# Recurrent tiles in thirds, attended products in a bank of their own, A S added to G v, first inverse level by 32x32 blocks

**Trace summary.** How to read it: one execution, slowest core, us unless ns; L and a number is a source line. 1 busy time by engine, 2 the same in 40 slices (tenths; PEclk the granted TensorE clock), 3 DMA queues, 4 the chain that set the end, 5 groups by cost and what they waited for, 6 DMA issues and landing times.

```text
span 1920.4 us, 31359 instructions
## 1 busy us (share of the span) xinstructions
PE 1845.5 (96%) x12463; PEld 1759.1 (92%) x12463; DVE 1041.3 (54%) x1297; ACT 477.7 (25%) x829; POOL 497.8 (26%) x302
## 2 busy tenths in 40 slices
PE   5999999999999979999989899999999999999998
PEld 5999999888999978888878899999999999999998
DVE  5977514777569846667768665454445544400000
ACT  4222224444321124444521222122221222100000
POOL 2222222222224310011112232322332233343322
PEclk9999999999999989999999899999999999999999
DMA  4122231344675693355454243333333222473221
GB/s 176 66 88 74 81 90 45 124 143 153 202 207 169 191 268 84 99 150 139 130 168 158 85 164 113 110 131 110 110 110 127 90 95 77 160 294 105 78 88 48
DMA packets 172495, 244.72 MB, mean 127 GB/s; under 512 B 60112, under 2 KB 129408, under 8 KB 171392
## 3 DMA queue, kind: packets, MB, share of 16 engines
q1 hardware_dynamic: 124744, 150.90, 25.2%
q10 hardware_dynamic: 47656, 92.46, 14.0%
HBM read 173.26 MB, written 88.87 MB: 136 GB/s over the span
## 4 chain that ended last, share of the span: by engine, by line
PE 84%; DVE 9%; issue 2%; DMA 2%; SPq 2%; ACT 1%; ACTq 0%; DVEq 0%
PE bank L2032 53%; PE bank L2573 13%; PE bank L2116 4%; PE bank L2138 2%; PE bank L2301 2%; PE bank L2492 1%; PE bank L2283 1%; PE bank L2052 1%; DVE gq L1621 1%; DVE nsum L1361 1%; PE bank L2184 1%; PE bank L2389 1%; DVE ob L1668 1%; PE bank L2249 1%; DVE qrt L1380 1%
## 5 line engine op out<-in xcount | busy, mean ns | idle before, releaser
L2032 PE MATMUL bank<-ahi,whi 128*128 128x344 f32 x1776 | 574.9, 324 | 0.7 <-ACT vst L868 0.6
L2032 PE MATMUL bank<-ahi,wlo 128*128 128x344 f32 x1776 | 568.1, 320 | 0.0
L2032 PE MATMUL bank<-alo,whi 128*128 128x344 f32 x1776 | 567.5, 320 | 0.0
L734 POOL TENSOR_SCALAR whi<-wraw 128x1024 fp32r<-128x1024 f32 x130 | 151.1, 1162 | 1159.9 <-PE bank L2032 811.5
L2032 PEld LDWEIGHTS bank<-ahi,whi 128*128 128x128 f32 x1776 | 334.3, 188 | 10.8 <-issue 8.4
L2032 PEld LDWEIGHTS bank<-alo,whi 128*128 128x128 f32 x1776 | 334.2, 188 | 1.5 <-issue 1.4
L2032 PEld LDWEIGHTS bank<-ahi,wlo 128*128 128x128 f32 x1776 | 334.2, 188 | 0.0
L736 POOL TENSOR_TENSOR wlo<-wraw,whi 128x1024 fp32r<-128x1024 f32 x130 | 319.9, 2461 | 10.8
L1958 DVE TENSOR_TENSOR ug<-bank,nrs 128x344 f32<-128x344 f32 x132 | 68.0, 516 | 231.0 <-PE bank L2032 230.0
L2573 PE MATMUL bank<-hhi,whi 128*128 128x344 f32 x528 | 168.2, 320 | 1.7 <-DVE yst L2015 1.1
L2573 PE MATMUL bank<-hhi,wlo 128*128 128x344 f32 x528 | 168.0, 319 | 0.0
(11 more groups left out here) (332 smaller groups left out, 3037.5 us busy)
## 6 DMA issues: line engine op xcount, KB each, us to landing
wraw<-in_wst SPq DMA_DIRECT2D x136, 512.0 KB, 3.5
hloT<-hlo_st ACTq DMA_DIRECT2D x22, 516.0 KB, 2.8
hlo<-hloT ACTq DMA_DIRECT2D x22, 516.0 KB, 9.8
gT<-stage ACTq DMA_DIRECT2D x16, 516.0 KB, 3.6
nq<-nqs SPq DMA_DIRECT2D x16, 512.0 KB, 3.4
nq<-nq SPq DMA_DIRECT2D x16, 512.0 KB, 4.6
out_qkT<-stage ACTq DMA_DIRECT2D x12, 516.0 KB, 2.9
gring<-gT ACTq DMA_DIRECT2D x12, 516.0 KB, 4.0
```

Source lines behind the costliest of these rows:

```text
L734: nc.gpsimd.tensor_scalar(whi[:, s], wraw[:, s], 1.0, 0.0, ALU.mult, ALU.add).then_inc(sem("w_hi"), 1)
L2032: last = pe.matmul(out[:, 0:PC], wpart[a][:, s, k], by[b][:, k, n * PC:(n + 1) * PC], start=(k == 0 and (a, b) == (0, 0)), stop=(k == KD - ...
```

**Starting point.**

- median of 3 runs: 1927.76 us (1921.32 to 1929.58)
- the profiled execution, time / span: 1922.29 us / 1920.4 us
- TensorE busy: 1845.5 us (96%)
- VectorE busy: 1041.3 us (54%)
- ScalarE busy: 477.7 us (25%)
- GpSimd busy: 497.8 us (26%)
- chain that ended last, TensorE / VectorE: 84% / 9%

**Reference program.**

```python
scores = jnp.einsum('brnqhd,brnkhd->brnhqk', qb, kb) * (dh ** -0.5)
scores = jnp.where(mask[None, None, :, None], scores, -jnp.inf)
lse = jax.nn.logsumexp(scores, axis=-1)
o = jnp.einsum('brnhqk,brnkhd->brnqhd', jnp.exp(scores - lse[..., None]), vb)
...
def step(S, inp):
    r_t, w_t, k_t, v_t, na_t, nb_t = inp
    sa = jnp.einsum('bhij,bhj->bhi', S, na_t)
    S = S * w_t[:, :, None, :] + sa[..., None] * nb_t[:, :, None, :] + v_t[..., None] * k_t[:, :, None, :]
    return S, jnp.einsum('bhij,bhj->bhi', S, r_t)

S, ys = lax.scan(step, wkv0.astype(f32), seq)
mean = jnp.mean(y, axis=-1, keepdims=True)
var = jnp.mean(jnp.square(y - mean), axis=-1, keepdims=True)
yn = ((y - mean) * lax.rsqrt(var + GN_EPS)).reshape(b, t, RWKV_WIDTH) * gn_g + gn_b
```

**Modification.** The first inverse level uses 32-wide blocks: the diagonal blocks are copied to `ti` and `tt` by GpSimd, and only the blocks below or above the diagonal are formed and copied in. P1 and the turn of A are gone; A S is accumulated into the bank of G v, and u = T (A S + G v). Attended products go to bank 3, and the scores of a unit wait for the copies of the turned weights of the unit before (`a_pt_cur`, `a_pt_prev`) instead of for its copied-out product. The steps of a tile are put in a new order on all engines; the first crossing of the next tile and the turn of its v are issued at the end of a tile (`begun`). The core of the diff:

```diff
 @block.sync: load_inverse(i)
-                    sp.wait_ge(sem("mm_x1"), 2 * i)
-                    sp.wait_ge(sem("tt_ready1"), 2 * i - 1)
+                    sp.wait_ge(sem("mm_x"), i)
+                    sp.wait_ge(sem("mm_join"), 3 * i)
+                    sp.wait_ge(sem("t_copied"), 2 * i)
...
 @block.gpsimd
+            def diagonal_blocks(i):
+                pool.wait_ge(sem("tb_loaded"), 16 * 8 * (i + 1))
+                if i:
+                    pool.wait_ge(sem("mm_x"), i)
+                else:
+                    pool.wait_ge(sem("u_dve"), U_DVE.index("z_out") + 1)
+                nc.gpsimd.tensor_copy(ti[:], tb[0][:]).then_inc(sem("t_copied"), 1)
+                if i:
+                    pool.wait_ge(sem("pe_tile"), step("mm_u", i - 1))
+                pool.wait_ge(sem("t_copied"), 2 * i + 1)
+                nc.gpsimd.tensor_copy(tt[:], tb[1][:]).then_inc(sem("t_copied"), 1)
+            for i in range(3):
+                diagonal_blocks(i)
+                pool.wait_ge(sem("t_copied"), 2 * i + 2)
             for u in range(8, 8 * G):
+                if u % 3 == 0 and u // 3 > 2 and u // 3 < NT:
+                    pool.wait_ge(sem("qz_ready"), 2 * (u - 8))
+                    diagonal_blocks(u // 3)
+                    pool.wait_ge(sem("t_copied"), 2 * (u // 3) + 2)
                 side_by_side(u)
...
 @block.scalar: turned(i, n) and the copy of P1
-                dst, b = ((vtm, 2), (atm, 3), (btm, 6), (ktm, 6))[n]
+                dst, b = ((vtm, 2), (btm, 6), (ktm, 6))[n]
-                nc.scalar.activation(p1[:], bank[2][:].rearrange("p (c t) -> p c t", c=4), ACT.Copy)\
-                    .then_inc(sem("act_tile"), 1)
...
 @block.vector
+            def crossed_blocks(i):
+                dve.wait_ge(sem("mm_join"), 3 * i + 1)
+                for first, second in pairs_of:
+                    src = bank[4][second, 0:RH * BL].rearrange("p (h x) -> p h x", h=RH)
+                    nc.vector.tensor_copy(xx[second, :, HD:HD + BL], src).then_inc(sem("join_ready"), 1)
+            def joined_blocks(i):
+                dve.wait_ge(sem("t_copied"), 2 * i + 1)
+                dve.wait_ge(sem("mm_join"), 3 * i + 2)
+                for first, second in pairs_of:
+                    src = bank[2][second, 0:RH * BL].rearrange("p (h x) -> p h x", h=RH)
+                    nc.vector.tensor_copy(ti[second, :, first], src).then_inc(sem("join_ready"), 1)
+                dve.wait_ge(sem("t_copied"), 2 * i + 2)
+                dve.wait_ge(sem("mm_join"), 3 * i + 3)
+                for q, (first, second) in enumerate(pairs_of):
+                    src = bank[2][0:BL].rearrange("p (h q x) -> p h q x", h=RH, q=2)[:, :, q]
+                    nc.vector.tensor_copy(tt[first, :, second], src).then_inc(sem("join_ready"), 1)
...
             def rwkv(i, before=True):      # vector, the new order
+                attend(scores, i, 0); centred(i - 1); joined_blocks(i); attend(attended, i - 1, 2)
+                masked(i, 0); crossed(i); attend(turned_weights, i, 0); scaled_state(i); joined(i)
+                attend(scores, i, 1); attend(attended, i, 0); masked(i, 1); inverse_deviation(i - 1, 0)
+                attend(turned_weights, i, 1); inverse_deviation(i - 1, 1)
+                attend(scores, i, 2); attend(attended, i, 1); normed(i - 1); finished(i - 1)
+                state(i); attend(turned_weights, i, 2); crossed_blocks(i + 1)
...
 @block.tensor
-                    pe.wait_ge(sem("a_out"), u)            # scores
-                    pe.wait_ge(sem("a_masked"), 2 * u)
+                    pe.wait_ge(sem("a_pt_cur"), u)
+                    pe.wait_ge(sem("a_pt_prev"), u)
+                b = 3 if u < 8 * G - 1 else 0              # attended
+                if u:
+                    pe.wait_ge(sem("a_out"), u)
+            def crossed_blocks(i):
+                for h in range(RH):
+                    for first, second in pairs_of:
+                        last = pe.matmul(bank[4][second, h * BL:(h + 1) * BL], nq[0][:, h, second], tb[0][:, h, first],
+                                         start=True, stop=True)
+                last.then_inc(sem("mm_join"), 1)
+            def joined_blocks(i):
+                pe.wait_ge(sem("turned"), 3 * i + 1)
+                pe.wait_ge(sem("join_ready"), 6 * i + 2)
+                for h in range(RH):
+                    for first, second in pairs_of:
+                        last = pe.matmul(bank[2][second, h * BL:(h + 1) * BL], tb[1][:, h, second], xx[:, h, HD:HD + BL],
+                                         start=True, stop=True)
+                last.then_inc(sem("mm_join"), 1)
+                for h in range(RH):
+                    out = bank[2][0:BL, h * HD:(h + 1) * HD].rearrange("p (q x) -> p q x", q=2)
+                    both = tb[1][:, h].rearrange("p (q b x) -> p q b x", q=2, b=2)[:, :, 1]
+                    last = pe.matmul(out, xx[:, h, HD:HD + BL], both, start=True, stop=True)
+                last.then_inc(sem("mm_join"), 1)
...
             def rwkv(i, before=True):      # tensor, the new order
+                attend(scores, i, 0); attend(attended, i - 1, 2); mean(i - 1); joined_blocks(i)
+                turn(bank[6], bt); key_products(i, 0); crossed(i); attend(turned_weights, i, 0)
+                variance(i - 1); joined(i); attend(scores, i, 1); attend(attended, i, 0)
+                key_products(i, 1); turn(bank[6], kt)
+                for c in range(4):
+                    pe.matmul(bank[2][:, c * P:(c + 1) * P], ar[:, c, 0], sm[:, c], start=(c == 0), stop=False,
+                              skip_group_check=True)
+                for h in range(RH):
+                    last = pe.matmul(bank[2][:, h * HD:(h + 1) * HD], gq[:, slot(h), 0], vtm[:, h * HD:(h + 1) * HD],
+                                     start=False, stop=(h == RH - 1), skip_group_check=True)
+                attend(turned_weights, i, 1)
+                for h in range(RH):
+                    last = pe.matmul(bank[4][:, h * HD:(h + 1) * HD], tt[:, h], gv[:, h * HD:(h + 1) * HD],
+                                     start=(h == 0), stop=(h == RH - 1), skip_group_check=True)
+                attend(scores, i, 2); attend(attended, i, 1)
                 ...                        # r S, G v, the state and y, as before
                 attend(turned_weights, i, 2)
+                if i + 1 < NT:
+                    begun(i + 1)           # crossed_blocks(i + 1), turn(bank[2], vt)
```

More of the change, by code:

```diff
@@ L126 @@
 STEPS = (
-    ("p1_ready", "gv_ready", "u_ready", "y_ready", "y_squared", "y_dev"),
+    ("gv_ready", "u_ready", "y_ready", "y_squared", "y_dev"),
     ("sm_ready", "s_sum", "s_ready"),
-    ("mm_p1", "mm_gv", "mm_u", "mm_s", "mm_y"),
+    ("mm_gv", "mm_u", "mm_s", "mm_y"),
     ("mm_mean", "mm_var"),
@@ L147, in by_chunk @@
     return order
-ZEROED = ("sums", "shifts", "blocks", "blocks_turned", "state", "scaled", "history")
+ZEROED = ("sums", "shifts", "blocks", "blocks_turned", "crossed", "state", "scaled", "history")
 SLOT = {
@@ L281, in program @@
         xx = mb.put("xx", [P, RH, P])
-        p1 = mb.put("p1", [P, 4, P])
         yv = mb.put("yv", [P, 4, P])
@@ L323, in program @@
         mb = Map(nc, big)
+        mb.at += rup(RW * 4)
         vtm = mb.put("vtm", [P, RW])
-        atm = mb.put("atm", [P, RW])
         btm = mb.put("btm", [P, RW])
@@ L346, in program @@
         tb = [mb.put(f"tb{a}", [P, RH, P]) for a in range(2)]
+        pairs_of = [(slice(2 * BL * q, 2 * BL * q + BL), slice(2 * BL * q + BL, 2 * BL * (q + 1))) for q in range(2)]
         yc = mb.put("yc", [P, 4, P])
@@ L1043, in turned @@
             def turned(i, n):
-                dst, b = ((vtm, 2), (atm, 3), (btm, 6), (ktm, 6))[n]
-                act.wait_ge(sem("mm_turn"), 4 * i + n + 1)
+                dst, b = ((vtm, 2), (btm, 6), (ktm, 6))[n]
+                act.wait_ge(sem("mm_turn"), 3 * i + n + 1)
                 nc.scalar.activation(dst[:], bank[b][:], ACT.Copy).then_inc(sem("turned"), 1)
@@ L1103, in rwkv @@
                 turned(i, 0)
-                turned(i, 1)
                 attend(weighed, i, 0)
@@ L1108, in rwkv @@
                     attend(store, i - 1, 2)
+                turned(i, 1)
                 attend(turned_weights, i, 0)
-                turned(i, 2)
-                turned(i, 3)
                 if before:
                     deviation(i - 1)
+                attend(weighed, i, 1)
                 attend(store, i, 0)
-                attend(weighed, i, 1)
-                act.wait_ge(sem("pe_tile"), step("mm_p1", i))
-                nc.scalar.activation(p1[:], bank[2][:].rearrange("p (c t) -> p c t", c=4), ACT.Copy)\
-                    .then_inc(sem("act_tile"), 1)
+                turned(i, 2)
+                act.wait_ge(sem("pe_tile"), step("mm_gv", i))
+                nc.scalar.activation(gv[:], bank[2][:], ACT.Copy).then_inc(sem("act_tile"), 1)
                 attend(turned_weights, i, 1)
```

(126 more changed lines are left out.)

**Predicted.** TensorE was taken to bound the eight recurrent tiles: net 3.3 to 3.7 us a tile, 26 to 30 us in all, less 4 us for new waits, leaves about 24 us, so 1904 us, range 1893 to 1921.

**After the run.** Change in run time: -1.1%.

The kernel now takes 1902.75 us (median of 4 runs, 1900.86 to 1909.9), against 1927.59 us (4 runs, 1921.32 to 1929.58) before: ratio 0.9888, 95% interval 0.9851 to 0.9925.

The account below looks back on a forecast made before the run.

Parts of the forecast that it names:

- about 3 us less for each tile: Recurrent tiles: net 3.3 to 3.7 us of TensorE work saved a tile, less about 0.5 us for new waits.
- TensorE sets the length of a tile: Recurrent tiles: TensorE is the limit, busy 33.50 of 34.50 us; other engines' savings only shorten waits of about 1 us.
- The turn of the a rows and A T cost 1.5 us a tile: TensorE work removed in each tile: the turn, half of 0.88 us, and the product A T, 1.09 us.
- A pass of a 32-wide block costs 40 to 45 ns: First inverse level: 80 added small passes at 40 to 45 ns take 3.2 to 3.6 us, replacing 5.35 us.
- Three attention units in series take 25.4 us: Attention in each tile: 8.45 us a unit, three in series 25.4 us, below the new tile of about 30 us.
- About 0.5 us a tile for new waits behind VectorE's small copies and GpSimd's diagonal copies, 4 us: Recurrent tiles: allowance for new waits behind these copies, taken off the gain, leaving about 24 us.
- The stretch that the forecast went by, 716 to 967 us: The part of the run taken as the eight recurrent tiles on which the change acts.
- The strongest way to be slower: First inverse level: 64-wide prices save only 1.5 us, copy chain adds 3 us waiting a tile; near 1940 us; slower 0.08.

**Why the forecast time was right, and which of its steps were not.**

The forecast was 1904 us and the kernel takes 1902.75 us, but two errors of opposite sign met in that number, so that it was hit so closely is in part luck: the forecast has about 3 us less for each tile, the six later tiles became 5.7 us shorter each (34.0 / 6), and a wait that the forecast does not have took a good part of that back. The main cause of the gain is that each tile has 4.9 us less work for TensorE (busy 33.48 to 28.54 us, mean of six tiles), on a stretch where TensorE is all but never idle. Some half of what the tiles won also needed the attended products' bank of their own and the order that it allows. Against this stands a wait of 37.20 us in the first tile, which the change brought in.

- *TensorE sets the length of a tile.* Right, and shown: with every small product issued three times, the kernel took 1930.45 us, and seven tiles grew by 26.1 us where TensorE's busy time grew by 27.1 and that of VectorE by 0.1.
- *The turn of the a rows and A T cost 1.5 us a tile.* Consistent with the traces: the first level gives 3.3 us, which leaves 1.6 of the 4.9 us. No run took this part alone.
- *A pass of a 32-wide block costs 40 to 45 ns, by carrying on the step from 128 to 64 wide.* Wrong size: 80 passes take 2.05 us, 26 ns each, so the first level saves 3.3 us and not 1.75 to 2.15. The step from 128 to 64 was no straight line to carry on: 112, 67 and 26 ns. The Trainium skill's page "TensorE: Matmul & The Clock Gate", section "LDWEIGHTS (loading the stationary operand)", says that the weight load goes by the number of columns and not by the contracted rows; the trace agrees for the product as a whole: 16 passes with 64 weight columns took, in the changed kernel, 1.07 us with 64 contracted rows (753.83 to 754.90) and 1.03 us with 128 (740.55 to 741.58), and those with 128 rows got cheaper with fewer columns. The same page, "Back-to-back issue gap", gives about 25 ns as the floor for a moving side of up to 64; the first 32 of the new small passes, in 0.63 us, ran at 20 ns a pass, so here the measurement goes below the page.
- *Three attention units in series take 25.4 us, under the new tile, because the next scores no longer wait for the attended product.* Right as far as the traces show: of the 3.4 us in which TensorE is not busy in the six later tiles, none is a wait for an exponential or a copy of an attention unit. And it weighs more than the forecast gave it. With the attended products put back into the scores' bank, and before the next scores as that bank asks, the kernel took 1927.99 us, ratio 1.0003 to the kernel before. Seven tiles were 21.3 us longer, 14.2 us of it in waits and 7.1 us in products, most of that at a granted clock of 0.54 over 14.85 us. Even so the six later tiles took 192.09 us there, against 208.59 before and 174.61 with the change, so about half of what these tiles won hangs on the bank and its order, and the other half is there without them; that the total fell back to that of before is due to the first tile's wait, which this run still has.
- *About 0.5 us a tile for new waits behind VectorE's small copies and GpSimd's diagonal copies, 4 us.* This is the step that failed, in both directions. In the later tiles waits became fewer (TensorE not busy 1.29 us a tile before, 0.56 after). In the first tile one copy of 1.04 us made TensorE stand for 37.20 us, because it stands in GpSimd's program behind two weight splits that wait until 714 us for a transfer. With that one copy moved ahead of the splits the kernel took 1884.5 us, ratio 0.9769: the wait had given back 23 us of a gain of 44 (from 0.9888 and 0.9769 of 1925 us; by the medians 18 of 41). The stretch that the forecast went by, 716 to 967 us, leaves the first tile out and holds seven tiles, not eight. The wait was to be seen before: the profile of the kernel before has those splits at 709.71 us, 32 us after its first recurrent tile began at 677.76. The Trainium skill's page "PSUM — Partial Sum Buffer", section "Engine vs sequencer instructions", says that the queues of ScalarE, VectorE and GpSimd are strictly first in, first out; the trace agrees, the copy's data being there 40 us before it ran.
- *Part of that wait cost nothing.* The second tile before waited 8.9 us for its loads and then ran partly at a low clock (mean 0.87 over 51.30 us); after, the first tile's wait covers that, and the same stretch takes 31.41 us at full clock. With the copy moved, a load wait of 10.60 us in front of the second tile comes back, with 12.78 us at a clock of 0.51, which is why 37.20 us of wait were worth only about 22 (21.75 at the end of the second tile, by the two traces).
- *The strongest way to be slower: small products at the price of 64-wide ones, and 3 us of waits in each tile.* Neither came: 26 ns a pass instead of 67, and fewer waits in the later tiles.

What stays open: the two traces of the kernel before and after differ by 12.6 us and the medians by 24.8. The first tile's wait depends on when a weight transfer lands and was 37.20, 34.77 and 30.29 us in the three traces that have it, each of another kernel; a part of that difference may be this, but it was not followed up. It also stays open when the granted clock falls: with the shared bank two tiles in a row had nearly the same waits, 1.08, 0.72 and 1.49 us and then 1.07, 0.73 and 1.50, and only in the second did it fall. And the bank was not tried without its order, nor the order without the bank.

**What to carry to other kernels.**

Where one engine is busy nearly the whole time, price the work taken from it by its own rows, and then ask whether a chain of other engines now sets the pace: here some half of what the tiles won came only with the bank that took a copy out of the chain. When a step moves to an idle engine, look not at its busy share but at what stands ahead of it in that engine's program, and until when that waits: the cost was one 1 us copy behind a split. Check the first and last round of a loop apart from the middle ones.

**What the runs showed of the hardware that was not expected.**

- Fp32 passes with 32 weight columns and 32 moving columns came every 20 ns at full clock (32 passes in 0.63 us), and 26 ns with the joins counted in; with 128 weight columns 112 ns.
- With the attended products in the scores' bank, the granted clock fell to 0.54 over 14.85 us in a tile where TensorE had waited 1.07, 0.73 and 1.50 us and nothing longer. In the tile before it had waited 1.08, 0.72 and 1.49 us and the clock stayed at 1.00. In the changed kernel, whose longest wait in the six later tiles is 0.85 us, it stayed at 1.00 in all of them.
- A wait taken away can bring the next one: with the 37.20 us gone by moving one copy, 10.60 us of loading and 12.78 us at half clock stood in its place.
